# Scores of two attention units in one visit, index scores of two pairs of heads in one visit, value products moved behind the scores

### What does this kernel compute?

```python
def swa_sink_attention(q, k, v, sinks, slopes):      # 8 heads, blocks of 128 queries, 256 keys
    scores = jnp.einsum("bnqhgd,bnkhd->bnhgqk", qb, kk)
    ...
    p = jax.nn.softmax(jnp.concatenate([scores, sink], axis=-1), axis=-1)[..., :-1]
    out = jnp.einsum("bnhgqk,bnkhd->bnqhgd", p, vv)

def diff_attention(...):                             # 4 heads of two maps, causal
    s = jnp.einsum("bqhmd,bkhmd->bhmqk", q_blk, k)
    ...
    p_diff = p[:, :, 0] - lam * p[:, :, 1]
    return jnp.einsum("bhqk,bkhe->bqhe", p_diff, v)

def sparse_mla_attention(q, c_kv, q_idx, k_idx, w_idx, w_uk, w_uv):   # 16 heads
    s_idx = jax.nn.relu(jnp.einsum('btjd,bsd->btjs', qi, k_idx_f))    # 8 index heads
    s_idx = jnp.einsum('btjs,btj->bts', s_idx, wi)
    s_idx = jnp.where(causal[None], s_idx, -jnp.inf)
    _, idx = lax.top_k(s_idx, topk)                  # topk = 128
    ...
    p = jax.nn.softmax(logits, axis=-1)
    o = jnp.einsum('bthk,btkc->bthc', p, c_sel)
```

### What does the change do?

In both attention loops TensorE issues the scores of two units, w + 2 and w + 3, at every even unit, and none at odd units. The value products of the windowed and of the latent attention move from behind the filler (or the transposes) to right behind the scores; those of the differential attention stay. An index visit computes two pairs of heads into all four PSUM banks, in 6 places of the two panels in place of 12, and waits for all four relus of the visit before. The work of the other engines keeps its order.

```diff
--- before.py
+++ after.py
@@ -257,7 +257,7 @@
 
 
         FIRST_TILES = [(0, 4), (0, 5), (0, 6), (1, 4)]
-        IDX_PLACES = {3: {4 + 2 * n: n for n in range(6)}, 4: {2 + 2 * n: 6 + n for n in range(6)}}
+        IDX_PLACES = {3: {5 + 4 * n: n for n in range(3)}, 4: {2 + 4 * n: 3 + n for n in range(3)}}
 
         block = ctx.enter_context(nc.Block())
 
@@ -634,10 +634,10 @@
             swa_scores(1)
             turn_values(0, 1)
             for w in range(32):
-                if w + 2 < 16:
-                    swa_scores(w + 2)
-                elif w + 2 < 32:
-                    diff_scores(w + 2)
+                for v in (w + 2, w + 3) if w % 2 == 0 and w + 2 < 32 else ():
+                    swa_scores(v) if v < 16 else diff_scores(v)
+                if w < 20 and w % NB == 0 and w >= NB:
+                    swa_pv(w // NB - 1)
                 if w < 23:
                     fill_piece(2 * w + 2)
                     fill_piece(2 * w + 3)
@@ -649,8 +649,8 @@
                 if w == 19:
                     mix_sums(0)
                 att_turn(w)
-                if w % NB == 0 and w >= NB:
-                    swa_pv(w // NB - 1) if w <= 16 else diff_pv(w // NB - 5)
+                if w % NB == 0 and w >= 20:
+                    diff_pv(w // NB - 5)
                 if w in (9, 10, 16, 17):
                     t = {9: 1, 10: 2, 16: 3, 17: 4}[w]
                     pe.wait_ge(evac, FIRST["fill1"][0] + (2 if t < 3 else 4))
@@ -721,21 +721,20 @@
             def idx_scores(v):
 
 
-                qb, pair = v // 4 + 1, v % 4
+                qb, two_pairs = v // 2 + 1, v % 2
                 n = (qb + 1) * P
-                if v == 0:
-                    pe.wait_ge(once("idx_split"), 2)
-                if v == 1:
-                    pe.wait_ge(once("idx_split"), 3)
-                if v >= 2:
-                    pe.wait_ge(once("idx_relu"), 2 * v - 2)
-                for k, (q, key) in enumerate(((QIH, KIH), (QIH, KIL), (QIL, KIH))):
-                    for m in range(2):
-                        rows = slice(m * HD, (m + 1) * HD)
-                        mm = pe.matmul(PX[:, (2 * v + m) % 4, 0:n], q[rows, pair, qb * P:(qb + 1) * P], key[rows, 0:n],
-                                       start=(k == 0), stop=(k == 2))
-                        if k == 2:
-                            mm.then_inc(once("idx_s"), 1)
+                pe.wait_ge(once("idx_split"), 3)
+                if v >= 1:
+                    pe.wait_ge(once("idx_relu"), 4 * v)
+                for j in range(2):
+                    pair = 2 * two_pairs + j
+                    for k, (q, key) in enumerate(((QIH, KIH), (QIH, KIL), (QIL, KIH))):
+                        for m in range(2):
+                            rows = slice(m * HD, (m + 1) * HD)
+                            mm = pe.matmul(PX[:, 2 * j + m, 0:n], q[rows, pair, qb * P:(qb + 1) * P], key[rows, 0:n],
+                                           start=(k == 0), stop=(k == 2))
+                            if k == 2:
+                                mm.then_inc(once("idx_s"), 1)
 
             p0 = FIRST["in2a"][0]
             acc = once("n5_acc")
@@ -841,12 +840,13 @@
             pe.wait_ge(once("mla_v"), 1)
             for u in range(32):
                 g, qb = divmod(u, NB)
-                if u + 2 < 32:
+                if u % 2 == 0 and u + 2 < 32:
                     mla_scores(u + 2)
+                    mla_scores(u + 3)
+                if qb == 0 and g >= 1:
+                    mla_pv(g - 1)
                 if u + 1 < 32:
                     filler(u + 1)
-                if qb == 0 and g >= 1:
-                    mla_pv(g - 1)
                 unit_turn("mla", PM, u, qb, 2)
                 if qb == 1 and g + 2 < 8:
                     if g >= 1:
@@ -1186,7 +1186,7 @@
             act.activation(QIH[:, 2:4, :], QI[:, 2:4, :], ACT.Copy).then_inc(once("qi_hi"), 1)
             hi_ahead(p0 + 2)
             for k in range(3, 7):
-                for u in [2 * v + m for v in IDX_PLACES.get(k, {}).values() for m in range(2)]:
+                for u in [4 * v + m for v in IDX_PLACES.get(k, {}).values() for m in range(4)]:
                     n = (u // 8 + 2) * P
                     act.wait_ge(once("idx_s"), u + 1)
                     if u >= 2:
@@ -1873,7 +1873,7 @@
             dve.tensor_tensor(QIL[:, 2:4, :], QI[:, 2:4, :], QIH[:, 2:4, :].bitcast(F32), ALU.subtract)\
                 .then_inc(once("idx_split"), 1)
             for t in range(3, 7):
-                for u in [2 * v + m for v in IDX_PLACES.get(t, {}).values() for m in range(2)]:
+                for u in [4 * v + m for v in IDX_PLACES.get(t, {}).values() for m in range(4)]:
                     idx_add(u)
                 if t == 5:
                     for _ in range(3):
```

### What does the profiler show before the change?

The page is one execution under the profiler, slowest core; times in us unless marked ns, Lnnn a source line. Parts: engine busy times, 40 slices in busy tenths (PEclk is TensorE's granted clock), DMA queues, the critical chain, the costliest instruction groups (busy, mean ns, idle before and its releaser), DMA issues. The chain is left out here.

```text
span 1312.7 us, 16074 instructions
## 1 busy us (share of the span) xinstructions
PE 1287.7 (98%) x5962; PEld 1013.9 (77%) x5962; DVE 853.8 (65%) x1480; ACT 591.3 (45%) x908; POOL 211.8 (16%) x169
## 2 busy tenths in 40 slices
PE   7999999999999999999999999999999999999997
PEld 6777667888888888888888887787777866668886
DVE  5655775898887378737873476688886355652243
ACT  5344667644443134313432355225774256663332
POOL 0333121000000000000000014440005411123551
PEclk9999999999999999999999999999999999999999
DMA  5211011132222322222222231322222210002421
GB/s 208 91 65 63 35 64 65 65 111 96 100 98 95 108 93 98 95 101 96 96 96 96 96 129 64 116 97 93 73 101 85 95 64 33 32 33 96 162 78 64
DMA packets 17851, 116.48 MB, mean 89 GB/s; under 512 B 1920, under 2 KB 2176, under 8 KB 4736
## 3 DMA queue, kind: packets, MB, share of 16 engines
q1 hardware_dynamic: 16240, 108.14, 23.4%
q10 hardware_dynamic: 1552, 7.55, 1.5%
HBM read 111.48 MB, written 4.19 MB: 88 GB/s over the span
## 5 line engine op out<-in xcount | busy, mean ns | idle before, releaser
L333 POOL TENSOR_TENSOR WL<-RAW,WH 128x512 fp32r<-128x512 f32 x156 | 208.5, 1368 | 1076.8 <-ACT WH L925 1076.8
L359 PE MATMUL PG<-XH,WH 128*128 128x512 f32 x928 | 367.2, 396 | 6.8 <-DVE WL L1430 5.2
L360 PE MATMUL PG<-XL,WH 128*128 128x512 f32 x928 | 362.1, 390 | 0.0
L361 PE MATMUL PG<-XH,WL 128*128 128x512 f32 x928 | 361.8, 390 | 0.0
L925 ACT ACTIVATE WH<-RAW 128x2048 fp32r<-128x2048 f32 x99 | 189.5, 1914 | 330.4 <-PE PG L361 210.3
L359 PEld LDWEIGHTS PG<-XH,WH 128*128 128x128 f32 x928 | 174.6, 188 | 51.3 <-issue 5.7
L361 PEld LDWEIGHTS PG<-XH,WL 128*128 128x128 f32 x928 | 174.6, 188 | 36.6
L360 PEld LDWEIGHTS PG<-XL,WH 128*128 128x128 f32 x928 | 174.7, 188 | 36.5 <-issue 1.2
L1387 DVE TENSOR_TENSOR WL<-RAW,WH 128x2048 fp32r<-128x2048 f32 x60 | 137.2, 2287 | 57.1 <-ACT WH L925 57.0
L1126 ACT ACTIVATE Z<-Z 128x512 f32<-128x512 f32 x32 | 20.3, 633 | 164.3 <-DVE Z L1715 164.3
L1699 DVE TENSOR_TENSOR U<-PG,R 128x1024 f32<-128x1024 f32 x32 | 39.1, 1223 | 49.9 <-PE PG L361 46.0
(11 more groups left out here) (325 smaller groups left out, 2110.3 us busy)
## 6 DMA issues: line engine op xcount, KB each, us to landing
RAW<-panels SPq DMA_DIRECT2D x100, 1024.0 KB, 4.7
x_spill<-XT ACTq DMA_DIRECT2D x1, 2048.0 KB, 6.6
XT<-x_spill ACTq DMA_DIRECT2D x1, 2048.0 KB, 7.9
out<-OT SPq DMA_DIRECT2D x8, 256.0 KB, 2.0
XT<-xT ACTq DMA_DIRECT2D x2, 512.0 KB, 9.2
XT<-xT SPq DMA_DIRECT2D x2, 512.0 KB, 9.0
RGW<-rgw ACTq DMA_DIRECT2D x1, 512.0 KB, 3.7
UK<-uk ACTq DMA_DIRECT2D x1, 512.0 KB, 4.6
```

What stands on the lines that cost most here:

```text
L333: ins = pool.tensor_tensor(WL[:, s].rearrange("p a b -> p (a b)")[:, piece], RAW[:, s, piece], WH[:, s].rearrange("p a b -> p (a b)")[:, p ...
L359: pe.matmul(o, WH[:, s, c, ms], xh[:, c, :], start=(c == 0), stop=False)
L360: pe.matmul(o, WH[:, s, c, ms], xl[:, c, :], start=False, stop=False)
L361: mm = pe.matmul(o, WL[:, s, c, ms], xh[:, c, :], start=False, stop=(c == DC - 1))
```

### How long did it take before?

| | before |
|---|---|
| median of 3 runs | 1316.18 us (1315.59 to 1316.46) |
| time of the profiled execution | 1314.73 us |
| span of the profile | 1312.7 us |
| TensorE matmul busy | 1287.7 us, 98% |
| TensorE weight loads busy | 1013.9 us, 77% |
| VectorE busy | 853.8 us, 65% |
| ScalarE busy | 591.3 us, 45% |
| GpSimd busy | 211.8 us, 16% |
| DMA | 116.48 MB, mean 89 GB/s |

### What was expected?

TensorE was taken to bound the kernel wherever the change acts. Savings of 12.3 us (attention visits), 2 (value products) and 2.5 (index visits), less 2 and 1 for waits, gave about 14 us off: 1302 us, range 1296 to 1309.

### What happened to the run time?

New time over old: 0.9955, so close to no change.

The change makes the kernel 6.0 us faster: 1310.33 us (1309.49 to 1310.73) against 1316.3 us before, a ratio of 0.9955 with a 95% interval of 0.9942 to 0.9968. The direction was forecast, but 1302 us was expected, and the time lies above the range of 1296 to 1309 us.

What follows compares the result with a forecast made beforehand.

Steps and rivals of the forecast that it cites:

- the one on waits: Second scores of a visit need logits of the unit before last but one; VectorE has slack, so 1 us of new waits.
- TensorE bounds these stages: Wherever the change acts; in the later attention TensorE is busy all 62.00 us, VectorE 37.32, ScalarE 39.38.
- each visit has a price: At each visit of scores TensorE loses 0.09 + 0.21 + 0.11, about 0.41 us, in switching; 30 fewer attention visits save 12.3 us.
- the four value products moved there: First attention: value products behind scores save about one switch of four, 0.2 us each; 2 us for eleven in all.
- 15 dropped visits and 7 moved value products: Latent attention: visits fall from 30 to 15 at 0.41 us each, moved products save 0.2 us each; 7.5 us expected.
- The index visits: Visits fall from 12 to 6, saving 2.5 us; 2 us taken back for the earlier split and emptying four banks.
- a wait of 0.4 us: At the first index visit, needing the whole split one place earlier, TensorE was said to wait 0.4 us already.

### Why was the prediction right on the direction and wrong on the size?

**The main cause: a new wait for the filler's PSUM bank took all that merging saved in the first attention.** The dense filler uses one bank, and each half panel must be copied out by VectorE (0.69 us) before the next half may start. Half panels end at even units. Before, the scores of the odd unit, and at four of these units a value product too, lay between the end of a half and the start of the next one. The change moved them ahead of the filler of the even units, where it needs no cover, and left only transposes in that place. From the first scores to the first back-turn of the output, TensorE was busy 168.5 us before and 165.4 after, but idle 4.6 us before and 8.7 after; the stretch grew from 173.1 to 174.1 us. With the double visits moved to the odd units it took 164.8 us and the kernel 1300.89 us, 9.4 us less than with the change. With the whole first attention put back, the kernel took 1309.57 us, no longer than with the change. With no visit merged, but the scores of the odd units put behind the filler, its waits for VectorE rose from 3.3 to 9.2 us and the kernel took 1326.8 us, 11.4 us longer than before. The gain of 6.0 us that was measured comes from the latent attention (4.7 us) and the index visits (about 1 us).

**The step that failed** is the one on waits: that the second scores need earlier logits, that VectorE has slack for them, and that 1 us of new waits is enough. The logits were indeed no trouble (one recorded wait of 0.6 us after the change). But the step looked only at what the moved scores themselves wait for, and not at what they had been covering where they stood. The filler's recorded waits for VectorE rose from 3.3 to 6.7 us. What the missed term cost is read between the transposes of units 1 and 17, where the granted clock is 1.00 throughout: 73.21 us after the change and 68.11 us with the visits at odd units, so 5.1 us. Seven recorded waits there make only 3.2 us, but a wait costs more than the idle time that is recorded for it:

```profile
84.52 0.60 PE L586 MATMUL PX<-IDN,PD 128*128 128x128 f32 x4
85.55 0.47 PE L505 MATMUL PX<-XH,WH 128*128 128x512 f32 x1 [0.44 <-DVE PROJ L1544]
```

Four transposes take 1.03 us to the waiting filler, 0.36 us where it does not wait: 0.67 us lost, of which 0.44 is recorded as idle. With two transposes it is 0.95 us against 0.14, the latter from the latent attention. Over the eight odd units of this part such differences add up to an estimated 5 us, which is the loss.

The whole stretch is 9.3 us shorter with the visits at odd units, but not all of that is this term. 3.6 us lie between units 17 and 21, where one long wait of the filler (2.8 us with the change, 2.3 us already before) shrinks to 0.5 us and the granted clock no longer falls behind it, which alone makes 1.6 us (the twelve filler matmuls there take 4.41 us with the change and 2.84 with the visits at odd units). Which of the moved instructions brings that about stays open.

The Trainium skill, "Perfetto Trace Analysis", section "Optimizing Tensor Performance", advises rotating independent matmul groups through several PSUM banks, so that emptying one overlaps with the matmuls of the next. The trace agrees with what happens without that: 0.56 us idle in front of a half panel, while its one bank was copied out. A second bank for the filler was not tried.

**What was right: TensorE bounds these stages, and each visit has a price.** The forecast put it at 0.41 us: 0.09 to enter, 0.21 to leave, 0.11 in the filler's first matmul, the first two by estimates of what the columns alone take. Where no wait hides it, this is what a dropped visit returns. Between units 1 and 17 before took 71.42 us and the kernel with the visits at odd units 68.11, 3.3 us less for eight visits: 0.41 us each. Nothing is left for the four value products moved there, for which 0.8 us was expected. The parts were not right, and that their sum was is luck. Two units of 256 columns take 1.07 us together, 0.64 us each before, so 0.21 us is saved; the transposes hand over to the filler after 0.36 us and not to scores after 0.52, another 0.16; and the filler's first matmul takes 0.31 us in place of 0.34. Together that is 0.40 us: 0.16 to enter, 0.21 to leave, 0.03 in the filler. The 14 visits that this kernel drops make 5.6 us of the 8.3 us that the stretch saved against before; most of the rest is the long wait and the lower clock between units 17 and 21, which before has as well.

The Trainium skill, "TensorEngine Tiling (Array Packing)", "Tiling Modes", under "Key Properties", states that a change of tiling mode drains TensorE, and a change of tile does not. The trace agrees: the 0.21 us of leaving came back when the second unit's scores, in the same mode, followed the first's.

**In the latent attention the price was set too high.** There 15 dropped visits and 7 moved value products were to bring 7.5 us; 4.7 us came. Over five groups of four units the mean went from 15.73 us to 15.00, 0.73 us less for two dropped visits and one moved product, where 1.0 us was forecast. The timeline after, which starts where a pair of units is scored and ends one group later, shows why:

```profile
1111.25 0.93 PE L812 MATMUL PG<-KT,QT 64*128 64x128 f32 x8
1112.11 0.50 PE L783 MATMUL PX<-XH,WH 128*128 128x512 f32 x1
...
1114.26 1.06 PE L799 MATMUL PX<-UV,CKV 128*128 128x128 f32 x8
1115.32 0.47 PE L783 MATMUL PX<-XH,WH 128*128 128x512 f32 x1
1115.62 0.40 PE L783 MATMUL PX<-XL,WH 128*128 128x512 f32 x1
...
1119.54 2.37 PE L822 MATMUL PX<-PTM,VV 128*64 128x512 f32 x16
1121.84 0.50 PE L783 MATMUL PX<-XH,WH 128*128 128x512 f32 x1
1122.18 0.39 PE L783 MATMUL PX<-XL,WH 128*128 128x512 f32 x1
...
1123.33 0.38 PE L690 MATMUL PX<-IDN,PM 128*128 128x128 f32 x2
1123.47 0.48 PE L783 MATMUL PX<-XH,WH 128*128 128x512 f32 x1
...
1126.34 0.93 PE L812 MATMUL PG<-KT,QT 64*128 64x128 f32 x8
```

One group of before, from scores to the same scores of the next group, for comparison:

```profile
1109.09 1.13 PE L813 MATMUL PG<-KT,QT 64*128 64x512 f32 x4
1110.15 0.50 PE L784 MATMUL PX<-XH,WH 128*128 128x512 f32 x1
...
1124.78 1.13 PE L813 MATMUL PG<-KT,QT 64*128 64x512 f32 x4
```

Of the two dropped visits, one stood behind the two transposes that begin a group: they now take 0.14 us to the filler (1123.33 to 1123.47), where they took 0.37 to the scores (1108.72 to 1109.09 before). The other stood behind the value matrices of the next group, and those take 1.06 us to the filler here, and 0.94 to 1.14 us over seven groups, 1.02 in the mean: no less than the 0.99 us that they took to the scores before, so no entry is saved there. In this place the filler also begins a new half in its one bank; whether that wait hides the saving was not tested. The first filler matmul keeps most of its extra time behind other small matmuls, 0.30 us at 1115.32 against 0.34 behind the value products. And the products themselves take 2.30 us to the next instruction on both sides, so moving them brought little.

**The index visits came out near the forecast.** About 1 us was saved where 0.5 us was expected: six visits fewer at an estimated 0.4 us, less 1.2 us of new waits of the matmuls for the relu, three times, by which the four banks are emptied. The forecast took 2 us back, in part for a wait of 0.4 us that it read at the first index visits. That was idle time of the weight loads and not of the matmuls: from 799.8 to 835.0 us the matmuls were busy for all of 35.20 us before, and the first double visit did not wait. Taken together, the forecast of 14 us missed 8 us in the first attention and 2.8 us in the latent one.

### What carries over to other kernels?

Before moving an instruction on the engine that bounds, ask not only what it will wait for in its new place, but what its time covered in the old one: a bank, a buffer or a copy that another engine turns around. When work is gathered into every second step, choose the step in which something must be waited for anyway; here the choice of odd or even moved the kernel by 9.4 us, while the change as a whole had gained 6.0. A price of a switch read between two neighbours holds only for those neighbours: look at what stands side by side once the visit is gone. And before a difference between two kernels is put down to one wait, look at the granted clock of the stretch: here it was 1.6 us of the difference.

### What did the runs show of the hardware that was not expected?

The turn-around of one PSUM bank between TensorE and VectorE was 1.18 us from the start of the last matmul of a half panel (112.76) to the first of the next (113.94), of which the copy itself was 0.69 us. Transposes of 128 columns hand over to the 128-row filler faster than to scores on 64 rows: four of them took 0.36 us to the filler (85.66 to 86.02) and 0.52 us to the scores (81.20 to 81.72).

The granted clock fell behind a single wait. In the four kernels whose filler waits 2.3 to 3.7 us for one late copy near 140 us (before, after, the first attention put back, the scores behind the filler), it is 0.83 or 0.84 over the 10 us in which that wait ends; with the visits at odd units, where that wait is 0.5 us, it is 1.00 from 130 to 150 us. At the lower level, 1.2 GHz, the filler's matmuls followed each other every 0.43 us, at 2.4 GHz every 0.23. That the wait makes the clock fall is likely by these five traces, but no run changed the wait alone.
